# Projecting the first channel group one token tile at a time

## The edit

The first group of each layer is projected one token tile at a time. TensorE transposes tile 0, projects group 0 for its 128 tokens, then transposes tile 1 and projects group 0 for that. VectorE takes tile 0's transposes before it normalizes tile 1.

```diff
--- before.py
+++ after.py
@@ -705,11 +705,6 @@
             def need(j):
                 pe.wait_ge(s_slot[j % 3].sem, slot_loaded(L, j))
 
-            for t in range(T):
-                pe.wait_ge(s_h.sem, L * T + t + 1)
-                transpose_tile(0, h_block, t)
-            pe.wait_ge(s_hT.sem, s_hT.at(L, 4))
-
             def channel_group(g):
 
                 need(J_CQ + g)
@@ -733,7 +728,22 @@
                         last = tr(ps[:, 2 + t, m * P:(m + 1) * P], conv_y[:, m, t * P:(t + 1) * P], ident)
                 last.then_inc(s_ct_p.sem, 1)
 
-            channel_group(0)
+            def first_group_tile(t):
+
+                pe.wait_ge(s_h.sem, L * T + t + 1)
+                transpose_tile(0, h_block, t)
+                need(J_CQ)
+                w = slot_view(J_CQ)
+                pe.wait_ge(s_hT.sem, s_hT.at(L, 2 * t + 2))
+                for m in range(4):
+                    at = (m % 2) * SEQ + t * P
+                    for k in range(KT):
+                        last = mm(ps[:, m // 2, at:at + P], w[:, k, m * P:(m + 1) * P], hT[:, k, t * P:(t + 1) * P],
+                                  start=(k == 0), stop=(k == KT - 1))
+                return last
+
+            first_group_tile(0)
+            first_group_tile(1).then_inc(s_static_used.sem, 1)
             channel_group(1)
             conv_transposes(0)
             channel_group(2)
@@ -1612,9 +1622,10 @@
 
             for t in range(T):
                 normed(0, t).then_inc(s_h.sem, 1)
-            dve.wait_ge(s_par.sem, 112 * (L + 1))
-            for t in range(T):
-                take_hT(0, "attn_norm", t)
+                if t == 0:
+                    dve.wait_ge(s_par.sem, 112 * (L + 1))
+                    take_hT(0, "attn_norm", 0)
+            take_hT(0, "attn_norm", 1)
             taps = col("conv").rearrange("p (m j) -> p m j", j=4)
 
             def conv(g):
```

## The computation

```python
def hybrid_layer(x, ...):
    h = rmsnorm(x, attn_norm)
    (a_q, ..., c_qkv, c_beta, c_a, c_g, gate_logits) = jnp.split(h @ w_in, IN_OFFSETS, axis=-1)
    ...
    c_qkv = jax.nn.silu(causal_depthwise_conv(c_qkv, gdn_conv))   # 1536 channels
    c_q, c_k, c_v = jnp.split(c_qkv, (GDN_K, 2 * GDN_K), axis=-1) # three groups of 512
    ...
    x = x + merged @ w_o
    x = x + hierarchical_moe(rmsnorm(x, ffn_norm), ...)
    x = x + jax.nn.sigmoid(rmsnorm(x, ple_norm) @ w_ple_gate) * (p_i @ w_ple)
```

## The kernel as it stood

| what | value |
|---|---|
| time, median of 3 runs | 1786.61 us |
| the three times | 1779.08, 1786.61, 1790.53 us |
| profiled execution: time from first to last instruction (span) | 1779.2 us |
| TensorE matmuls busy | 1437.6 us, 81% of the span |
| VectorE busy | 396.2 us, 22% |
| ScalarE busy | 223.8 us, 13% |
| chain that ended last, by engine | TensorE 54%, DMA 31%, SyncE queue 10% |
| granted TensorE clock, mean | 0.900 |
| HBM read | 500.53 MB |

### Profiler output for the unedited kernel

How to read it: one execution, slowest core, us unless ns; L and a number is a source line. 1 busy time by engine, 2 the same in 40 slices (tenths; PEclk the granted TensorE clock), 3 DMA queues, 4 the chain that set the end, 5 groups by cost and what they waited for, 6 DMA issues and landing times.

```text
span 1779.2 us, 19379 instructions
## 1 busy us (share of the span) xinstructions
PE 1437.6 (81%) x7804; PEld 827.1 (46%) x7805; DVE 396.2 (22%) x755; ACT 223.8 (13%) x423; POOL 37.6 (2%) x36
## 2 busy tenths in 40 slices
PE   7999999997757665767989999999977567666778
PEld 6667888853212221222376677887522122212223
DVE  3442514134000000000244335141330000000002
ACT  1221212120000000000212222111200000000002
POOL 0011000000000000000000210000000000000000
PEclk9999999999787787887999999999997878868879
DMA  7332034398999999999552320334899999999993
GB/s 256 120 142 95 1 142 142 106 398 329 420 420 420 421 421 421 421 421 421 183 200 95 142 95 32 136 117 150 355 381 420 421 421 421 421 421 421 420 404 118
DMA packets 98640, 502.44 MB, mean 282 GB/s; under 512 B 7778, under 2 KB 10340, under 8 KB 48148
## 3 DMA queue, kind: packets, MB, share of 16 engines
q1 hardware_dynamic: 98068, 498.79, 69.9%
q0 software_dynamic: 512, 2.81, 0.4%
HBM read 500.53 MB, written 1.05 MB: 282 GB/s over the span
## 4 chain that ended last, share of the span: by engine, by line
PE 54%; DMA 31%; SPq 10%; DVE 2%; issue 1%; ACT 1%; DVEq 0%; ACTq 0%
PE ps L701 12%; DMA work<-in_w_gate_e 10%; DMA work<-in_w_down_e 10%; DMA work<-in_w_up_e 10%; SPq L602 10%; PE ps L1027 9%; PE ps L1210 6%; PE ps L1046 5%; PE ps L722 5%; PE ps L1132 3%; PE ps L1248 2%; PE ps L865 1%; PE ps L877 1%; PE ps L1198 1%; PE ps L1192 1%
## 5 line engine op out<-in xcount | busy, mean ns | idle before, releaser
L1210 PE MATMUL ps<-work 128*32 128x512 f32 x1536 | 270.3, 869 | 188.1 <-DMA work<-in_w_gate_e 97.3
L1290 ACT ACTIVATE work<-ps 128x512 f32<-128x512 f32 (+3 forms) x208 | 109.5, 552 | 1143.4 <-PE ps L1233 403.9
L1210 PEld LDWEIGHTS ps<-work 128*32 128x32 f32 x1536 | 61.2, 151 | 393.7 <-issue 170.0
L701 PE MATMUL ps<-ring,hT 128*128 128x512 f32 (+2 forms) x576 | 220.8, 538 | 3.9 <-DVE hT L1604 3.9
L1027 PE MATMUL ps<-hT,ring 128*128 128x256 f32 x768 | 169.1, 380 | 0.0
L1611 DVE SCALAR_TENSOR_TENSOR work<-work,ps 128x512 f32<-128x512 f32 (+1 forms) x44 | 32.4, 735 | 568.1 <-ACT work L1290 568.1
L1027 PEld LDWEIGHTS ps<-hT,ring 128*128 128x128 f32 x768 | 145.3, 190 | 20.9 <-issue 1.4
L701 PEld LDWEIGHTS ps<-ring,hT 128*128 128x128 f32 x576 | 104.3, 194 | 103.5 <-issue 99.7
L1210 PE MATMUL ps<-ring,work 128*32 128x512 f32 x512 | 87.7, 847 | 69.9 <-DMA ring<-in_w_gate_e 41.6
L1248 PE MATMUL ps<-work 128*32 128x512 f32 x768 | 97.5, 654 | 29.8 <-DMA work<-in_w_down_e 23.0
L1046 PE MATMUL ps<-work,ring 128*128 128x256 f32 x384 | 85.1, 380 | 2.9 <-ACT work L1290 2.9
(11 more groups left out here) (273 smaller groups left out, 1045.5 us busy)
## 6 DMA issues: line engine op xcount, KB each, us to landing
work<-in_w_gate_e SPq DMA_DIRECT2D x96, 1024.0 KB, 26.1
work<-in_w_up_e SPq DMA_DIRECT2D x96, 1024.0 KB, 26.8
work<-in_w_down_e SPq DMA_DIRECT2D x96, 1024.0 KB, 26.5
ring<-in_w_in SPq DMA_DIRECT2D x26, 2048.0 KB, 8.1
ring<-in_w_up_e SPq DMA_DIRECT2D x32, 1024.0 KB, 25.4
ring<-in_w_gate_e SPq DMA_DIRECT2D x32, 1024.0 KB, 25.1
ring<-in_w_down_e SPq DMA_DIRECT2D x32, 1024.0 KB, 27.3
ring<-in_w_o SPq DMA_DIRECT2D x4, 2048.0 KB, 7.7
```

What stands on the lines that cost most here:

```text
L701: last = mm(ps[:, bank, at:at + n], hT[:, k, t * P:(t + 1) * P], w[:, k, c0:c0 + n], start=(k == 0), stop=(k == w.shape[1] - 1))
L1210: last = mm(ps[CAP * j:CAP * (j + 1), bank, :], xgT[:, 4 * c + k, CAP * j:CAP * (j + 1)], in_slot(n)[:, j, k, :], start=(c + k == 0), stop ...
L1290: return nc.scalar.activation(*args, **kw)
```

## Timing with the edit

Change in run time: +0.57%.

| | before | after |
|---|---|---|
| time, median | 1782.89 us (15 runs) | 1793.83 us (15 runs) |
| lowest to highest | 1779.08 to 1790.53 us | 1790.83 to 1797.45 us |
| span of the profiled execution | 1779.2 us | 1790.3 us |
| matmul instructions | 7804 | 7932 |

The ratio of the times is 1.0057, 95% interval 1.0045 to 1.0069: by the ratio the changed kernel takes 10.2 us more (8.0 to 12.3 us; 0.0057 x 1782.9 = 10.2), and the two medians are 10.9 us apart. The forecast was 4.7 us more, at 1790 us.

What follows compares the result with a forecast made beforehand. The prediction took TensorE's instruction stream to set the time where the change acts. Losses of 3.1 us in layer 0 and 1.6 us in layer 1 gave 4.7 us more, 1790 us, with a range of 1781 to 1798 us.

Steps and rivals of the forecast that it cites:

- sooner start in layer 1: Layer 1, group 0: matmuls can start once tile 0's take has ended, about 1.45 us sooner, leaving a 1.6 us loss.
- no gain in layer 0: Layer 0, first matmul: the weights forbid an earlier start, so the layer loses 1.0 + 2.05 = 3.1 us.
- the price of the shape: Group 0, each layer: 128 instructions of 128 columns at 0.117 us take about 15.0 us, 1.0 us more than 13.95.
- the turn in mid-group: Group 0, each layer: tile 1's transposes follow tile 0's matmuls and the next matmuls await VectorE's take, some 2.05 us.
- tile 0 was costed at the full clock: Group 0, both layers: each tile priced at 0.117 us an instruction, about 7.5 us, from a dense stream of 576 instructions.
- the loss goes to the end: After group 0: the end of the mixer releases the expert loads, so both layers' losses reach the end, 4.7 us, 0.26%.
- strongest rival: Start of the expert stream: it absorbs both delays, leaving layer 1's sooner start alone, about 1785 us; no separate chance given.

## Afterwards

### Why the prediction was right in kind and half the size

**The main cause.** The prediction forecast 1790 us, 4.7 us slower. The changed kernel takes 1793.83 us and is 10.2 us slower (ratio 1.0057, 1.0045 to 1.0069). Most of that, about 7.05 us, is that the first channel group holds TensorE, which sets the time there, longer: 4.1 us in layer 0 and 2.95 us in layer 1. The largest part of this that the prediction did not have is tile 0's matmuls, which begin at half clock, 3.2 us. About 3 us more are a fall of the clock in the mixer. The terms of the first group, from the two traces:

| term | predicted, both layers | in the traces |
|---|---|---|
| 128 columns in place of 256: 2 x 7.41 us in place of 13.95 | 2.0 | 1.74 |
| tile 1's transposes and take between the halves (23.34 to 25.16 us in layer 0) | 4.1 | 3.64 |
| sooner start in layer 1: 2.75 us from its first transposes, 4.29 before | -1.45 | -1.54 |
| tile 0's matmuls at half clock: 8.82 and 9.21 us in place of 7.41 | 0 | 3.21 |
| sum | 4.7 | 7.05 |

That the time came within 4 us of the forecast is partly luck: the forecast stood on the median of three runs of the kernel before, 1786.61 us, which is 3.7 us above the median of fifteen, 1782.89 us, and so made up for part of the loss that it missed.

**Right: no gain in layer 0, a small one in layer 1.** The prediction said that layer 0's first matmul cannot start sooner because the weights land last, and that layer 1's can by 1.45 us. The first matmul of layer 0 still waited for the load; layer 1's came 1.54 us sooner.

**Right: the price of the shape.** It was read from other 128-column matmuls of the kernel before, at 0.117 us an instruction; at full clock a tile took 7.41 us for 64, 0.116 us each. The extra cost was put at 1.0 us a layer and came to 0.87.

**Right: the turn in mid-group is paid.** Predicted at 2.05 us a layer, it was 1.82 us, of which TensorE stood idle 0.94 us. With tile 1's transposes moved into the middle of tile 0's matmuls that idle time vanished, and the ratio was 1.0032 (1.0012 to 1.0051) in place of 1.0057. That the turn costs time at the end is so shown; its size is read from the trace, since the 4.5 us that came back are more than the 1.9 us of idle time.

**Wrong: tile 0 was costed at the full clock.** This is the term that failed: the prediction priced both tiles at 0.117 us an instruction and put nothing for the clock. The 0.117 us came from a dense stream; in a window of it, 32 instructions in 3.40 us from 1283.5 us, the granted clock was 1.00, that is 2.4 GHz. The transposes of both tiles, 3.3 us in a row before the change, had also been the work that came ahead of the first matmul; the change leaves one tile's, 1.97 us, and a wait. In layer 1 the granted clock then stood at 0.50 from 901.2 to 904.9 us, 17 instructions in 3.70 us, where the kernel before had 1.00 from its first matmul. In layer 0 the pace was the same, 13 instructions in 2.88 us. With extra transposes that kept TensorE busy before and after tile 0's own, and nothing else changed, tile 0 took 7.41 us in both layers and the ratio fell from 1.0057 to 1.0031 (1.0016 to 1.0047). The three traces with only tile 0's transposes ahead of its matmuls (the changed kernel, the one with the turn inside, the one with the mixer's wait filled) have this slow start in all six first groups. The order of the kernel before is no sure protection: with both tiles' transposes put back ahead of the 128-column matmuls, layer 1's first 2.45 us still ran at 0.50 in the one trace taken. The Trainium skill, page "TensorE: Matmul & The Clock Gate", section "Part 1: The HAM clock gate", says that the clock is gated by how busy the engine has lately been and takes two values; the granted clocks 0.50 and 1.00 here agree.

**Left out: a later fall of the clock.** The prediction had no term behind group 0; the other 3 us or so came from there. In the middle of each mixer TensorE waits 2.0 us for VectorE. In the trace of the changed kernel the clock fell behind that wait in layer 1, and the next steps took 8.42 us in place of 5.17; in the trace of the kernel before it fell in neither layer. With the wait filled with transposes in both kernels the difference between them was 7.5 us (ratios 1.0035 and 0.9993), close to the 7.05 us above. Why the changed kernel should meet this fall more often is open: the wait is the same in both. With the wait unfilled, the traces of the four kernels with a 128-column group 0 have the fall in 5 of 8 passes through a mixer, and those of the two with 256 columns in none of 4, which may still be chance. Moving the transposes of both tiles back ahead of the 128-column matmuls left 5.0 us (ratio 1.0028, 1.0014 to 1.0041), of which its group 0 explains 2.2 us; its trace has the fall in both layers. Of the 11.1 us between the two profiled executions some 1.7 us arise later still, among layer 1's expert loads (9.4 us at 1336 us of the kernel before, 11.0 us at 1753), and no run here says why.

**Right: the loss goes to the end.** The prediction's strongest rival was that the expert stream absorbs the delays. It did not: layer 1's first transposes came 3.34 us later than before (898.44 and 895.10 us), behind the whole expert stream of layer 0; that is about the 4.1 us of layer 0's first group less the 0.9 us by which its weights landed sooner in that execution. A plain delay of 7.0 us put at this place in the kernel before cost 9.8 us (6.4 to 13), so the loads did not hide that either. Whether such a delay costs more than itself that run cannot say.

### What to carry to other kernels

Before a batch of matmuls is cut in two so that it can start on half of its input, look at what stands ahead of it and between the halves: here the sooner start was worth 1.5 us in one layer and nothing in the other, while the second half's wait cost 1.8 us in each. Work that looks like overhead ahead of a batch (transposes, here) may be what has the clock at 2.4 GHz when the batch begins, so price the first matmuls after a wait at both levels of the clock. When two traces differ by less than a per cent, look for falls of the clock in stretches that the change doesn't touch before giving the whole difference to the change.

### What the runs showed of the hardware

Behind a wait of only 2.0 us, with matmuls on both sides, the granted clock fell to 0.50 in some passes: for the changed kernel in layer 1 but not in layer 0, for the kernel with both tiles turned first in both. The Trainium skill, page "TensorE: Matmul & The Clock Gate", section "HAM oscillation — how this bites in real kernels", tells of such falls behind waits for loads; here the wait was for VectorE. With the wait filled with transposes none of 4 passes had the fall.

Transposes alone were followed by the full clock: in the kernel before TensorE waited 5.2 us ahead of layer 1, ran 16 transposes and waited 0.96 us, and the granted clock was 1.00 from the first matmul behind them.

Even the kernel before is not free of a slow first group: its variant with the filled wait ran 8 instructions in its first 3.45 us of group 0 in layer 0 and 45 in the 9.30 us from 19.70 us, 0.43 and 0.21 us each (the window prints 1.00 for both, so this is read from the pace).
